# RWKV inputs: the values' convolution read from PSUM, turned values moved into the first step, key factors and copies on ScalarE

## The chip, the cores and the metric

The kernel runs on one core of one Trainium2 chip. The metric is the device time of one launch in microseconds (us). All data are float32; the large matrix products are made from operands that are split into a high and a low part (three products each).

The engines of a core are TensorE (PE in the profile, its weight loads PEld), VectorE (DVE), ScalarE (ACT), GpSimd (POOL) and SyncE (SP, which issues transfers). Each runs its own list of instructions in order and waits for semaphores. SBUF is the memory on the core, PSUM the memory with 8 banks that TensorE writes.

## The reference, cut to what matters

One layer of an encoder trunk over 1024 tokens: a combined projection feeds windowed attention, differential attention and a bidirectional RWKV-7 mixing; then an output projection, cross attention and a feed-forward part follow. The change touches only the inputs of the RWKV part:

```python
def rwkv7_bidir(c, conv, w0, w_up, a0, a_up, g_up, k_k, k_a, r_k, ln_g, ln_b):
    cp = jnp.pad(c, ((0, 0), (1, 1), (0, 0)))
    c = cp[:, :-2] * conv[0] + cp[:, 1:-1] * conv[1] + cp[:, 2:] * conv[2]
    r, k, v, wd, ad, gd = split_last(c.astype(f32), RWKV_SIZES)
    ...                                   # decay from wd, a = sigmoid(a0 + ad @ a_up)
    kk = heads(k * k_k)                   # then divided by its norm
    kd = heads(k * (1.0 + (a - 1.0) * k_a))
    ...
    def step(S, inp):                     # one scan per direction, outputs summed
        wt, kkt, kat, kt, vt, rt = inp
        S = (S * wt[..., None, :]
             - jnp.einsum('...vk,...k->...v', S, kkt)[..., :, None] * kat[..., None, :]
             + vt[..., :, None] * kt[..., None, :])
        return S, jnp.einsum('...vk,...k->...v', S, rt)
```

The convolution has three taps over time for each channel. The values v are the last channels of the projection to be made.

## The kernel before, in words

Activations lie with channels on partitions and time on the free axis: `CIN[:, c, 0:T+2]` is projected channel group c (128 channels, one pad column at each end), and `CV[:, c, :]` is the same memory two columns on, where the convolved result is written. Groups 4 and 5 are the values.

**The last projection job.** PE runs the input projection as 12 jobs (`NJ`), each four pieces of weights. The last, j = 11, makes the values in PSUM banks 0 to 3 (two banks for each group), while the last window-attention units run between its pieces. ACT then copies the four banks to `CIN` (`evac_proj`, L1008) and makes the exponentials of the decay (`decay_exp`, L1180, and L1197), and the sigmoids of the second direction (`r_sigmoids(1, ...)`, L1110), which read what PE makes in `r_inputs(1, ct)` (L2332).

**The convolution of the values.** DVE does `conv(6)` and `conv(7)`: for each group a multiplication by the first tap (L1631) and two fused multiply-adds (L1633, L1635), all 128x1024 from SBUF to SBUF. At the same time POOL does the first half of `kd_steps`: key factor (L739), times key (L740), and sigmoid times normalized key (L743).

**From there to the first step.** PE turns the values (`v_turned(q)`, q = 0 to 3, four 128x128 transposes each, L2447) into banks 6 and 7, and DVE copies each to `VT` (L1717), in its list between `first_keys(0, 0)` and `first_keys(1, 0)` (L1711 to L1713) and after the latter. `r_keys(ct, 0)` (L1705, L1706) closes DVE's preparation. PE then waits for all of `VT`, for `r_pre` (first_keys), for `r_kd_used` (r_keys), and for `mix_moved` 48, a 1 MB transfer of window outputs (`MIX<-OW`) that SP issues once ACT has finished the exponentials (`r_exp` 5).

**The steps.** 19 steps (`for p in range(STEPS)`) run a pipeline over 16 jobs (8 tiles of 128 tokens, two directions); in step p job p is `new`, job p-1 `mid`, p-2 `old`, p-3 `done`. PE's order for a new job is `gram` (L2460, then transposes L2509), `system`, `xq(new, 0)` (L2535 and L2460; it reads `VT`), `inverse(new, 0)`, `xq(new, 1)`. In step p = 0 there is only a new job, so the list is short; step 1 begins on PE with `inverse(mid, 1)`. DVE masks the Gram products (L1805) and the system (L1813, L1815), adds to the inverse (L1820), and has `first_keys(0, 1)` and `(1, 1)` in step 0. ACT copies (`keys_t` L1202, `sides` L1207, `xq` L1213). POOL makes `coupling` (L785), and has the second half of `kd_steps` in step 0. The preparation of the second direction is spread over steps 0 to 7 on DVE and POOL. Everything is hand ordered; nothing here is placed by a planner.

Banks: slots of the jobs use 0 to 5, `CHAIN` is bank 6 (used from step 3 on), `FRONT` is bank 7.

Of the kernel before, what the change touches and what calls it, by code (L numbers as in the profile page):

```python
# [55 lines left out]
def build(nc, io):  # L56
    out = io["out"]
    ctx = ExitStack()
    with ctx:
# [51 lines left out]
        KN = at("KN", 132, [2, T])  # L111
        KK = at("KK", 108, [2, T])
# [513 lines left out]
        def _(pool):  # L626
# [104 lines left out]
            pool.wait_ge(w_used, 4 * NJ)  # L731
            pool.memset(CIN[:, 4:6, 0:1], 0.0)
            pool.memset(CIN[:, 4:6, T + 1:T + 2], 0.0).then_inc(pads, 1)
            def kd_steps():

                pool.wait_ge(w_used, 4 * NJ)
                for t in (slice(0, 512), slice(512, T)):
                    for ct in range(2):
                        link(pool.tensor_scalar(KS[:, ct, t], S3_[:, ct, t], col(PTC_KA + ct), OKA[:, ct:ct + 1], ALU.mult, ALU.add))  # L739
                        link(pool.tensor_tensor(KS[:, ct, t], KS[:, ct, t], CV[:, 2 + ct, t], ALU.mult))  # L740
                        yield
                        pool.wait_ge(r_kk, ct + 1)
                        pool.tensor_tensor(S3_[:, ct, t], S3_[:, ct, t], KK[:, ct, t], ALU.mult).then_inc(r_kd, 1)  # L743
                        yield
# [152 lines left out]
        def _(act):  # L897
# [214 lines left out]

            def w_exps(u):
# [32 lines left out]
            for j in range(6, NJ):  # L1146
# [13 lines left out]
                if j == J_AK + 2:  # L1160
                    for n in range(W_FIRST - 1, NWU + 3):
                        w_place(n)
                evac_proj(j)
# [34 lines left out]
            r_sigmoids(1, range(4))  # L1198
# [32 lines left out]
            for p in range(STEPS):  # L1231
# [9 lines left out]
                if new:  # L1241
                    sides(new)
                if old:
                    inverse_t(old)
                if new:
                    xq(new, 0)
                if old:
                    wu(old)
# [4 lines left out]
                if new:  # L1253
                    xq(new, 1)
                if p == 2:
                    next(exps1[p])
# [228 lines left out]
        def _(dve):  # L1485
# [229 lines left out]
            def v_turned(q):  # L1715
                dve.wait_ge(r_vt, q + 1)
                dve.tensor_copy(VT[:, 2 * q:2 * q + 2, :], PS[:, 6 + q % 2, :].rearrange("p (t c) -> p t c", t=2)).then_inc(r_vte, 1)  # L1717
# [9 lines left out]
            dve.wait_ge(pads, 2)  # L1727
            conv(6)
            conv(7)
            first_keys(0, 0)  # L1730
            v_turned(0)
            v_turned(1)
            first_keys(1, 0)
            v_turned(2)
            v_turned(3)
# [402 lines left out]
        def _(pe):  # L2138
# [297 lines left out]
            pe.wait_ge(job_evac, 4 * NJ)  # L2436
# [3 lines left out]
            def v_turned(q):  # L2440
                pe.wait_ge(r_conv, 8)
                pe.wait_ge(w_mix, NWU)
                if q >= 2:
                    pe.wait_ge(r_vte, q - 1)
                for i in range(2):
                    for ct in range(2):
                        mm = pe.transpose(PS[:, 6 + q % 2, 2 * P * i + P * ct:2 * P * i + P * ct + P], CV[:, 4 + ct, (2 * q + i) * P:(2 * q + i + 1) * P], ID)  # L2447
                mm.then_inc(r_vt, 1)

            for q in range(NT // 2):  # L2450
                v_turned(q)
            pe.wait_ge(r_sig, 6)
            r_inputs(1, 1)
            pe.wait_ge(r_vte, NT // 2)
# [16 lines left out]
            def state_out(j):  # L2471

                t = kr(j.d)
                pe.wait_ge(c_z, (NCH - 1) * j.d + 2 * j.k + 1)
# [63 lines left out]
            def xq(j, l):  # L2538
# [6 lines left out]
                if l == 0:  # L2545
                    for ct, hp, c, rh, rc in blocks():
# [74 lines left out]
            for p in range(STEPS):  # L2621
# [13 lines left out]
                if new:  # L2635
                    system(new)
                if done and done.k:
# [12 lines left out]
                if new:  # L2650
                    xq(new, 0)
                if old:
                    wu(old)
# [12 lines left out]
                if new:  # L2666
                    xq(new, 1)
                if done:
# [357 lines left out]
```

## Time and profile before

| | us |
|---|---|
| median of 3 runs | 1669.22 |
| lowest to highest | 1665.13 to 1674.52 |
| the profiled execution, its time | 1664.04 |
| its span, first to last instruction | 1662.2 |

PE is busy for 1597.1 us of the span (96%), DVE for 811.1 (49%), POOL for 761.5 (46%), ACT for 733.6 (44%). The stage that the change touches lies between 498 us (the last projection matmul ends) and some 560 us from the span's start. Of the page's 40 slices one covers 499 to 540 us: in it PE's digit is 5, its lowest, and DVE's is 8. The granted clock of TensorE is given as a share of 2.4 GHz: 1.00 is 2.4 GHz, 0.50 is 1.2 GHz.

A row of the timeline is: start in us, duration in us (of the merged instructions), engine, line, operation, output<-inputs, shape, number of instructions, and in brackets the idle time of the engine just before and who ended it.

### The profile page before, as it was taken

The numbers are of one execution on the slowest core, as the hardware profiler recorded it, in microseconds if no ns is written. First come the engines' busy times: TensorE is split into PE (matmuls) and PEld (weight loads), VectorE is DVE, ScalarE is ACT, GpSimd is POOL, SyncE is SP. The second block draws the span as 40 slices with busy tenths as digits, with TensorE's granted clock in tenths as the row PEclk, the third lists the DMA queues.
The fourth block names the chain that finished last, engine by engine and source line by source line (L and its number), as shares of the span: only waits on it lengthen the run. The fifth ranks groups of instructions, "written<-read, shape, count | busy, mean of one in ns | idle before, by whom it ended". The sixth has DMA issues, their size and how long they took to land.

```text
span 1662.2 us, 31842 instructions
## 1 busy us (share of the span) xinstructions
PE 1597.1 (96%) x13137; PEld 1317.0 (79%) x13137; DVE 811.1 (49%) x1308; ACT 733.6 (44%) x1394; POOL 761.5 (46%) x682
## 2 busy tenths in 40 slices
PE   7999999999995999999999999999999999999998
PEld 5888888777774778877898877888888888888886
DVE  4104888427448766543522648443343344344336
ACT  5324888643663444433454744224323323322325
POOL 4221666121337733544464016547556556554651
PEclk9999999999997999999999999999999999999999
DMA  6110000221000010016333002012012101111203
GB/s 210 52 45 30 1 1 1 70 70 37 14 1 31 4 55 5 23 60 242 100 116 107 1 26 89 32 52 76 27 50 77 58 30 66 64 39 51 77 0 127
DMA packets 62734, 92.08 MB, mean 55 GB/s; under 512 B 4450, under 2 KB 45568, under 8 KB 62336
## 3 DMA queue, kind: packets, MB, share of 16 engines
q1 hardware_dynamic: 61728, 88.13, 15.7%
q0 software_dynamic: 864, 1.93, 0.5%
q8 instruction: 105, 1.72, 0.4%
q14 instruction: 37, 0.30, 0.1%
HBM read 82.70 MB, written 6.29 MB: 54 GB/s over the span
## 4 chain that ended last, share of the span: by engine, by line
PE 87%; DVE 7%; ACT 3%; issue 2%; POOL 1%; DMA 1%; SPq 0%; DVEq 0%; ACTq 0%; POOLq 0%
PE PS L2887 8%; PE PS L2888 8%; PE PS L2889 8%; PE PS L2460 7%; PE PS L2161 5%; PE PS L2162 5%; PE PS L2164 5%; PE PS L2894 4%; PE PS L2895 4%; PE PS L2896 4%; PE PS L2176 4%; PE PS L2178 3%; PE PS L2177 3%; PE PS L2260 3%; PE PS L2304 3%; PE PS L2535 2%
## 5 line engine op out<-in xcount | busy, mean ns | idle before, releaser
L639 POOL TENSOR_TENSOR WL<-RAW,WH 128x512 fp32r<-128x512 f32 x116 | 163.1, 1418 | 370.1 <-ACT WH L936 369.9
L2161 PE MATMUL PS<-HH,WH 128*128 128x512 f32 x416 | 165.2, 397 | 0.3 <-DVE SM L1541 0.3
L2106 DVE TENSOR_TENSOR X<-PS,X 128x512 f32<-128x512 f32 x160 | 110.6, 692 | 109.2 <-PE PS L2896 109.2
L842 POOL TENSOR_TENSOR WL<-WU_RAW,WH 128x512 fp32r<-128x512 f32 x60 | 77.3, 1296 | 188.6 <-ACT WH L919 188.5
L2162 PE MATMUL PS<-HL,WH 128*128 128x512 f32 x416 | 162.1, 390 | 0.0
L2894 PE MATMUL PS<-WH,FH 128*128 128x512 f32 x352 | 137.0, 389 | 1.7 <-DVE FL L2060 1.7
L2896 PE MATMUL PS<-WH,FL 128*128 128x512 f32 x352 | 137.0, 389 | 0.0
L2895 PE MATMUL PS<-WL,FH 128*128 128x512 f32 x352 | 136.9, 389 | 0.0
L2164 PE MATMUL PS<-HH,WL 128*128 128x512 f32 x416 | 133.5, 390 | 0.0
L936 ACT ACTIVATE WH<-RAW 128x512 fp32r<-128x512 f32 x117 | 71.4, 629 | 131.2 <-PE PS L2164 48.1
L2887 PE MATMUL PS<-HH,WH 128*128 128x512 f32 x320 | 124.5, 389 | 0.0
L2888 PE MATMUL PS<-HL,WH 128*128 128x512 f32 x320 | 124.5, 389 | 0.0
L2889 PE MATMUL PS<-HH,WL 128*128 128x512 f32 x320 | 124.5, 389 | 0.0
L785 POOL TENSOR_TENSOR s_LT<-s_G,CN 128x256 f32<-128x256 f32 x80 | 62.6, 791 | 97.0 <-PE PS L2460 58.4
L842 POOL TENSOR_TENSOR WL<-WG_RAW,WH 128x512 fp32r<-128x512 f32 x60 | 82.0, 1374 | 27.2 <-ACT WH L919 27.0
L2887 PE MATMUL PS<-QTR_R,WH 128*128 128x512 f32 x240 | 93.5, 389 | 0.7 <-ACT UP L1430 0.7
L2888 PE MATMUL PS<-QTR_R,WH 128*128 128x512 f32 x240 | 93.4, 389 | 0.0
L2889 PE MATMUL PS<-QTR_R,WL 128*128 128x512 f32 x240 | 93.4, 389 | 0.0
L1592 DVE CUSTOM_DVE_ANT_0 E__71<-PS,TAB 128x1024 f32<-128x1024 f32 x64 | 78.2, 1225 | 30.8 <-PE PS L2260 29.9
L2161 PEld LDWEIGHTS PS<-HH,WH 128*128 128x128 f32 x416 | 78.2, 188 | 17.5 <-issue 1.9
L2164 PEld LDWEIGHTS PS<-HH,WL 128*128 128x128 f32 x416 | 78.1, 188 | 16.7
L2162 PEld LDWEIGHTS PS<-HL,WH 128*128 128x128 f32 x416 | 78.2, 188 | 15.5 <-issue 0.2
(416 smaller groups left out, 3889.1 us busy)
## 6 DMA issues: line engine op xcount, KB each, us to landing
WD_RAW<-in_ffn_w_down SPq DMA_DIRECT2D x44, 256.0 KB, 2.6
RAW<-in_w_in SPq DMA_DIRECT2D x43, 256.0 KB, 2.9
WG_RAW<-in_ffn_w_gu SPq DMA_DIRECT2D x20, 512.0 KB, 4.2
WU_RAW<-in_ffn_w_gu SPq DMA_DIRECT2D x20, 512.0 KB, 4.5
RAW<-in_w_out SPq DMA_DIRECT2D x28, 256.0 KB, 2.8
XT<-in_x SPq DMA_DIRECT2D x8, 512.0 KB, 6.7
X<-in_x SPq DMA_DIRECT2D x8, 512.0 KB, 6.4
RAW<-in_x_wq SPq DMA_DIRECT2D x16, 256.0 KB, 2.6
```

Source lines behind the costliest of these rows:

```text
L639: pool.tensor_tensor(w_low, raw_at(p), w_high.bitcast(F32), ALU.subtract).then_inc(w_lo, 2 if p < N_VAL else 1)
L842: pool.tensor_tensor(w_low, quarter(kind, i, name), w_high.bitcast(F32), ALU.subtract).then_inc(w_lo, 1)
L2161: pe.matmul(where(ct, i), wh[:, k, c], ah(kt)[:, t0:t0 + n], start=first and starts(ct, i), stop=False, skip_group_check=True)
L2162: pe.matmul(where(ct, i), wh[:, k, c], al(kt)[:, t0:t0 + n], start=False, stop=False, skip_group_check=True)
L2164: mm = pe.matmul(where(ct, i), wl[:, k, c], ah(kt)[:, t0:t0 + n], start=False, stop=last, skip_group_check=True)
L2460: return pe.matmul(dst, lhsT, rhs, start=start, stop=stop, skip_group_check=True)
L2887: pe.matmul(dst, wh[:, k], bh[:, k], start=start and k == 0, stop=False, skip_group_check=True)
L2888: pe.matmul(dst, wh[:, k], bl[:, k], start=False, stop=False, skip_group_check=True)
L2889: mm = pe.matmul(dst, wl[:, k], bh[:, k], start=False, stop=k == 3, skip_group_check=True)
L2894: pe.matmul(PS[:, bank, :], FH[:, k, t], wh, start=k == 0, stop=False, skip_group_check=True)
L2895: pe.matmul(PS[:, bank, :], FH[:, k, t], wl, start=False, stop=False, skip_group_check=True)
L2896: return pe.matmul(PS[:, bank, :], FL[:, k, t], wh, start=False, stop=k == 1, skip_group_check=True)
```

## The change

- ACT no longer copies the values' banks to `CIN`. After the last job it makes, in this order: key factor (0, 0) into `KS` (an Identity activation with a scale and a bias column, 128x512), for each value group the first tap straight from its two banks into a new buffer `TMPV`, shifted by one column (128x1023), and key factor (1, 0). Then the exponentials as before; then key factors (0, 1) and (1, 1); then only the first two sigmoids of the second direction, and the copy of `v_turned(0)`.
- DVE does `conv_values(6)` and `(7)`: two fused multiply-adds for each group, which read the second and third taps' operand from PSUM, and a copy of the last column. It no longer multiplies by the first tap, and no longer copies `VT`.
- POOL's `kd_steps` lose the L739 operation and wait for ACT's factor instead. Its two pad memsets before go too.
- ACT copies `VT` (`v_copy`).
- PE waits for `r_conv` 8 ahead of `r_inputs(1, 0)` (it waited for the copies from the banks, `job_evac`), because the banks are now read until then. Ahead of the steps it turns only q = 0. `v_turned(1)`, `r_inputs(1, 1)`, `v_turned(2)` and `v_turned(3)` go into step p = 0, all through bank 6. The `r_vte` waits go to the first readers.
- ACT's list of step 0 takes `v_copy(1)` after `sides`, the sigmoids 2 and 3 and `v_copy(2)` after `xq(new, 0)`, and `v_copy(3)` after `xq(new, 1)`.

```diff
@@ POOL
-            pool.wait_ge(w_used, 4 * NJ)
-            pool.memset(CIN[:, 4:6, 0:1], 0.0)
-            pool.memset(CIN[:, 4:6, T + 1:T + 2], 0.0).then_inc(pads, 1)
...
-                        link(pool.tensor_scalar(KS[:, ct, t], S3_[:, ct, t], col(PTC_KA + ct), OKA[:, ct:ct + 1], ALU.mult, ALU.add))
-                        link(pool.tensor_tensor(KS[:, ct, t], KS[:, ct, t], CV[:, 2 + ct, t], ALU.mult))
+                        pool.wait_ge(r_act, 3 + ct + (2 if t.start else 0))
+                        pool.tensor_tensor(KS[:, ct, t], KS[:, ct, t], CV[:, 2 + ct, t], ALU.mult)
@@ ACT
+            def key_factor(ct, half):
+                t = slice(512 * half, 512 * half + 512)
+                act.activation(KS[:, ct, t], S3_[:, ct, t], ACT.Identity, bias=OKA[:, ct:ct + 1], scale=col(PTC_KA + ct)).then_inc(r_act, 1)
+
+            def v_copy(q):
+                act.wait_ge(r_vt, q + 1)
+                act.activation(VT[:, 2 * q:2 * q + 2, :], PS[:, CHAIN, :].rearrange("p (t c) -> p t c", t=2), ACT.Copy).then_inc(r_vte, 1)
...
+                if j == NJ - 1:
+                    act.wait_ge(w_used, 4 * NJ)
+                    act.wait_ge(r_conv, 6)
+                    key_factor(0, 0)
+                    for ct in range(2):
+                        act.activation(TMPV[:, ct, 1:T], PS[:, 2 * ct:2 * ct + 2, :].rearrange("p b t -> p (b t)")[:, 0:T - 1], ACT.Identity,
+                                       scale=col(PTC_CONV + CONV[6 + ct])).then_inc(job_evac, 2)
+                    key_factor(1, 0)
+                    continue
...
-            r_sigmoids(1, range(4))
+            key_factor(0, 1)
+            key_factor(1, 1)
+            r_sigmoids(1, range(2))
+            v_copy(0)
...
+                if p == 0:
+                    v_copy(1)
                 if old:
                     inverse_t(old)
                 if new:
                     xq(new, 0)
+                if p == 0:
+                    r_sigmoids(1, range(2, 4))
+                    v_copy(2)
...
                 if new:
                     xq(new, 1)
+                if p == 0:
+                    v_copy(3)
@@ DVE
-            def v_turned(q):
-                dve.wait_ge(r_vt, q + 1)
-                dve.tensor_copy(VT[:, 2 * q:2 * q + 2, :], PS[:, 6 + q % 2, :].rearrange("p (t c) -> p t c", t=2)).then_inc(r_vte, 1)
+            def conv_values(n):
+                c = CONV[n]
+                made, tmp = PS[:, 2 * (c % 2):2 * (c % 2) + 2, :].rearrange("p b t -> p (b t)"), TMPV[:, c % 2, :]
+                dve.wait_ge(job_evac, 4 * (NJ - 1) + 2 * (c % 2) + 2)
+                link(STT(tmp, made, col(PTC_CONV + 8 + c), tmp, ALU.mult, ALU.add))
+                STT(CV[:, c, 0:T - 1], made[:, 1:T], col(PTC_CONV + 16 + c), tmp[:, 0:T - 1], ALU.mult, ALU.add)
+                dve.tensor_copy(CV[:, c, T - 1:T], tmp[:, T - 1:T]).then_inc(r_conv, 1)
...
-            dve.wait_ge(pads, 2)
-            conv(6)
-            conv(7)
+            dve.wait_ge(w_pv, NWU)
+            link(dve.memset(TMPV[:, :, 0:1], 0.0))
+            conv_values(6)
+            conv_values(7)
             first_keys(0, 0)
-            v_turned(0)
-            v_turned(1)
             first_keys(1, 0)
-            v_turned(2)
-            v_turned(3)
@@ PE
-            pe.wait_ge(job_evac, 4 * NJ)
+            pe.wait_ge(r_conv, 8)
             pe.wait_ge(w_nm, NWU)
             r_inputs(1, 0)
...
-            for q in range(NT // 2):
-                v_turned(q)
-            pe.wait_ge(r_sig, 6)
-            r_inputs(1, 1)
-            pe.wait_ge(r_vte, NT // 2)
+            v_turned(0)
             pe.wait_ge(r_pre, 2)
...
                 if new:
                     system(new)
+                if p == 0:
+                    v_turned(1)
...
                 if new:
                     xq(new, 0)
+                if p == 0:
+                    pe.wait_ge(r_sig, 6)
+                    r_inputs(1, 1)
+                    v_turned(2)
...
                 if new:
                     xq(new, 1)
+                if p == 0:
+                    v_turned(3)
```

## Rows read from the trace of the kernel before

**Rows 1.** The page: the chain that ended last, share of the span by engine.
```profile
PE 87%; DVE 7%; ACT 3%; issue 2%; POOL 1%; DMA 1%; SPq 0%; DVEq 0%; ACTq 0%; POOLq 0%
```

**Rows 2.** The chain that ended last, in order of time (start, us, what).
```profile
497.62 0.47 PE PS L2164 x2
...
499.65 0.77 DVE TMP L1631
...
517.17 1.29 issue
```

**Rows 3.** Timeline of DVE: one operation alone, then from the convolutions to the keys.
```profile
476.58 1.27 DVE L1633 SCALAR_TENSOR_TENSOR TMP<-CIN,SM,TMP 128x1024 f32<-128x1024 f32 x1
...
500.44 1.99 DVE L1633 SCALAR_TENSOR_TENSOR TMP<-CIN,SM,TMP 128x1024 f32<-128x1024 f32 x1
...
508.08 2.17 DVE L1635 SCALAR_TENSOR_TENSOR CIN<-CIN,SM,TMP 128x1024 f32<-128x1024 f32 x1
...
511.68 1.32 DVE L1717 COPY VT<-PS 128x512 f32<-128x512 f32 x2
...
517.55 0.69 DVE L1706 TENSOR_TENSOR BKt<-S__99,BKt 128x512 f32<-128x512 f32 x1
```

**Rows 4.** Timeline of PE: inputs, turned values, step 0 and the head of step 1.
```profile
500.23 1.99 PE L2332 MATMUL PS<-CIN,WA 64*128 64x512 f32 x8 [2.15 <-ACT CIN L1008]
510.30 1.97 PE L2447 MATMUL PS<-CN,CIN 128*128 128x128 f32 x8 [8.08 <-DVE CIN L1635]
...
514.38 2.79 PE L2332 MATMUL PS<-CIN,WA 64*128 64x512 f32 x8
518.46 1.10 PE L2460 MATMUL PS<-KR,BKt 64*64 64x128 f32 x32 [1.29 <-issue]
519.49 0.66 PE L2509 MATMUL PS<-CN,BKt 128*128 128x128 f32 x4
...
522.86 0.69 PE L2535 MATMUL PS<-CN,s_Q 128*128 128x128 f32 x2 [0.92 <-DVE s_Q L1815]
...
525.44 0.65 PE L2460 MATMUL PS<-s_XQ 64*64 64x32 f32 x16 [0.82 <-ACT s_XQ L1213]
...
528.38 0.65 PE L2460 MATMUL PS<-s_XQ 64*64 64x32 f32 x16 [0.61 <-ACT s_XQ L1213]
528.83 1.96 PE L2460 MATMUL PS<-KR,BKt 64*64 64x128 f32 x32
530.73 1.11 PE L2509 MATMUL PS<-CN,BKt 128*128 128x128 f32 x4
```

**Rows 5.** Timeline of ACT after the last projection job.
```profile
498.11 2.06 ACT L1008 ACTIVATE CIN<-PS 128x512 f32<-128x512 f32 x4 [1.29 <-PE PS L2164]
...
503.82 0.28 ACT L1197 ACTIVATE SM<-S__98 128x32 f32<-128x32 f32 x1
504.12 1.28 ACT L1110 ACT_TABLE_LOAD   x1
```

**Rows 6.** Timeline of POOL: beside the convolutions, and in step 0.
```profile
499.87 1.49 POOL L740 TENSOR_TENSOR KS<-KS,CIN 128x512 f32<-128x512 f32 x1
...
521.77 0.77 POOL L739 TENSOR_SCALAR KS<-S__99,SM 128x512 f32<-128x512 f32 x1
```

**Rows 7.** Busy time by stretch: us, engines' busy time (instructions), PEclk, DMA share, GB/s.
```profile
506.00:508.00 2.00, 0.00 (x0) 0.00 (x0) 2.00 (x1) 1.53 (x2) 1.92 (x2) 0.50 1.03 395
...
516.00:518.00 2.00, 1.17 (x6) 0.19 (x2) 1.93 (x4) 0.78 (x1) 0.00 (x0) 0.99 0.00 0
...
528.00:530.00 2.00, 1.62 (x40) 1.62 (x44) 0.71 (x2) 0.33 (x1) 1.92 (x2) 0.50 0.00 0
```

**Rows 8.** DVE operations that read one operand from PSUM: a timeline row, a page's group.
```profile
742.67 1.23 DVE L1905 SCALAR_TENSOR_TENSOR YY<-PS,YY 128x1024 f32<-128x1024 f32 x1 [1.44 <-PE PS L2685]
...
L2106 DVE TENSOR_TENSOR X<-PS,X 128x512 f32<-128x512 f32 x160 | 110.6, 692 | 109.2 <-PE PS L2896 109.2
```

**Rows 9.** DMA issues from 480 to 560 us: KB each, median us to landing.
```profile
MIX<-OW SPq DMA_DIRECT2D x1, 1024.0 KB, 4.6
```

More of the change, by code:

```diff
@@ L111, in build @@
         KN = at("KN", 132, [2, T])
+        TMPV = at("TMPV", 132, [2, T])
         KK = at("KK", 108, [2, T])
@@ L2440, in v_turned @@
             def v_turned(q):
-                pe.wait_ge(r_conv, 8)
                 pe.wait_ge(w_mix, NWU)
-                if q >= 2:
-                    pe.wait_ge(r_vte, q - 1)
+                if q:
+                    pe.wait_ge(r_vte, q)
                 for i in range(2):
                     for ct in range(2):
-                        mm = pe.transpose(PS[:, 6 + q % 2, 2 * P * i + P * ct:2 * P * i + P * ct + P], CV[:, 4 + ct, (2 * q + i) * P:(2 * q + i + 1) * P], ID)
+                        mm = pe.transpose(PS[:, CHAIN, 2 * P * i + P * ct:2 * P * i + P * ct + P], CV[:, 4 + ct, (2 * q + i) * P:(2 * q + i + 1) * P], ID)
                 mm.then_inc(r_vt, 1)
-            for q in range(NT // 2):
-                v_turned(q)
-            pe.wait_ge(r_sig, 6)
-            r_inputs(1, 1)
-            pe.wait_ge(r_vte, NT // 2)
+            v_turned(0)
             pe.wait_ge(r_pre, 2)
@@ L2473, in state_out @@
                 t = kr(j.d)
+                if j.g == 0:
+                    pe.wait_ge(r_vte, NT // 2)
                 pe.wait_ge(c_z, (NCH - 1) * j.d + 2 * j.k + 1)
@@ L2545, in xq @@
                 if l == 0:
+                    if j.d == 0:
+                        pe.wait_ge(r_vte, t // 2 + 1)
                     for ct, hp, c, rh, rc in blocks():
```

## The prediction

> **What bounds the kernel now.** I read the page first: the chain that ended last is 87% TensorE [rows 1], so an edit on the other engines counts only where PE stands still for them. Then the chain in order of time: PE's last projection matmul ends at 498.1 us and the first Gram product of the steps starts at 518.46 [rows 2, 4]; in the 20.4 us between, the chain runs over ACT's first two bank copies and then over DVE, from 499.65 on. The reader is to see that nothing but DVE bounds this stretch: its timeline has no wait from 499.65 to 518.24, where the last `r_keys` operation ends (517.55 + 0.69) [rows 3], and PE begins 0.2 us behind it (the "issue" of the chain [rows 2] ends there). In PE's own timeline r_inputs and the turned values lie inside that wait, with 8.08 us of idle time before the latter [rows 4]. PE has to do 2.0 + 2.0 + 1.9 + 2.8 us of small work there, none of it last.
>
> **Part 1: the convolutions.** Before, DVE needs 499.65 to 510.25 for both groups, 10.6 us. Alone on the machine a fused multiply-add took 1.27 us, beside POOL's key operations 1.99 to 2.17 [rows 3, 6]. After, four of them remain, each with one operand from PSUM. The nearest rows for such a form are 1.23 us for the same operation and shape, and a mean of 692 ns over 160 operations of 128x512, while POOL is busy for nearly half of the span [rows 8]; so I take 1.25, and 0.1 for each column copy and its gap: 2.65 for a group, 5.3 for both. The upper bound is that they are held up by POOL as the old ones were: 4 x 0.9 = 3.6 us more; the lower is 4 x 1.23 and nothing for the column copies, 0.4 less. POOL's next operations, which now begin with L740, then run beside them.
>
> The SBUF page of the Trainium skill (SBUF — State Buffer, its part on the shared port pair) says that a DVE instruction with at most one SBUF input outside the two-port modes doesn't contend with GpSimd, and one with two does. The trace agrees for the old form (1.27 against 1.99 to 2.17); for the new one no row of this stage shows it. By that page the sum stays as here; without it, it would be that of rival B.
>
> **When they can start.** ACT begins at 498.11 [rows 5] with a key factor (128x512 from SBUF). Four bank copies of that size take 2.06 us, so one occupies about 0.5; the first tap of 1023 columns is about 1.0, twice a 512 copy, and ends its tail 0.1 later. So the first tap is there at 498.15 + 0.5 + 1.1 = 499.8 (before, DVE began at 499.65), the second at 500.8, before DVE wants it. `conv_values` runs from 499.85 to 505.2 (before 510.25). A bound for the activations: nothing less to 0.2 us more each for the two column operands, so up to 0.4 later.
>
> **Part 2: to the first Gram product.** Behind the convolutions DVE has two `first_keys` and two `r_keys`. Of the stretch 510.28 to 518.24 the four copies of `VT` take 1.32 for two [rows 3], 2.5 us in slots; the rest, 5.5 us, stays. Its inputs are there: the exponentials come 1.1 us later than before (ACT's three us in place of 1.9), still by 505.2, and POOL's first two key pairs, without L739, by about 504. DVE ends at 505.2 + 5.5 = 510.7, the Gram product starts at 511.0: **7.4 us earlier**.
>
> What must be hidden behind it: PE now waits for `r_conv` 8 (505.2) ahead of `r_inputs(1, 0)`; only `v_turned(0)` and the first Gram product queue behind that wait, and ACT's first sigmoids wait for it. PE has then been idle since 498.1. Before, the clock stood at 0.50 in 506:508 after PE had stopped at 502.2, and was back at 0.99 in 516:518 with work since 510.30 [rows 7, 4]. So I count both at 0.50: `r_inputs` 1.99 doubled less its tail, 3.7, and four transposes 0.98 (half of 1.97 for eight [rows 4]): 505.25 + 4.7 = 510.0, hidden by 1 us. The transfer `MIX<-OW` is issued when the exponentials are done, 503.82 + 0.28 [rows 5] plus 1.1 = 505.2, lands 4.6 us later [rows 9] at 509.8: hidden by 1.2 us, and it is next to be late. SP has nothing else queued that is wanted here. ACT's sigmoids 0 and 1 and `v_copy(0)` run from 509.0 to 511.8; `keys_t` needs ACT later than that.
>
> **Part 3: step 0.** PE's list gets three `v_turned` and `r_inputs(1, 1)`. Cost at 0.50: 3 x 0.98 = 2.9 for the turned values; `r_inputs` 2.0 at full clock to 3.7 at half, I take the 2.8 of the row where the clock changes [rows 4]: 5.7 in all. Cover: the waits at the places where they stand, 0.92, 0.82 and 0.61 us [rows 4], 2.35. So 3.4 us come onto the path. The first Gram product of 32 costs 1.96 at half clock (528.83) and 1.10 at full (518.46) [rows 4]; before it ran at full, now I count half: 0.9. Together 4.3 (between 2.6, all at full clock and the Gram product as before, and 6.1, with `r_inputs` at 3.7 and each 16-matmul group and transpose pair of the step's head slower too). ACT's added copies and sigmoids lie beside PE's added work: its list has 1.2 to 3.5 us of idle time between operations here, and the one that PE waits for, `xq(new, 1)`, comes after sigmoids that end during `inverse` and `xq`. POOL loses two L739 (0.77 and more) [rows 6], no path before. Step 1 then begins 7.4 - 4.3 = 3.1 us earlier than 528.38, at 525.3.
>
> **Part 4: step 1.** Before it ran at clock 0.50 [rows 7], after a step 0 in which PE had stood idle for 3.6 us in pieces. Now step 0 is dense from `xq(new, 0)` on. If step 1 is at full clock, its Gram product saves 0.86, its four transposes 0.45 (1.11 against 0.66 [rows 4]) and the small groups until DVE's next operation about 0.4: **1.7 us**. Bounds 0 and, with the same for step 2, 3.5. Beyond these steps nothing is changed.
>
> **Sum.** 7.4 - 4.3 + 1.7 = 4.8 us earlier, and all that follows is bound by PE with transfers well ahead, so the gain arrives at the end. The profiled execution took 1664.04 (span 1662.2), so it would be 1659.2. The median of the runs shown is 5.2 above that execution, and the result will be such a median: 1669.2 - 4.8 = **1664.4**.
>
> **Rivals.**
> A, the likeliest, 0.60: the sum above, 1664.4; by the bounds of parts 3 and 4 between 1661.0 and 1668.
> B, not faster, 0.15: POOL and the new multiply-adds hold each other up at DVE, at 2.17 us each in place of 1.25. `r_conv` 8 comes at 508.8, `r_inputs` and `v_turned(0)` at half clock end at 513.5, DVE at 514.4: the Gram product is only 3.8 us earlier, step 0 costs up to 6.1 more, step 1 gives back at most 1. So 1.3 us slower, 1670.5. For it: the four old operations were all held up [rows 3]. Against: rows 8. It decides against the change from 0.9 us for each operation on.
> C, more, 0.15: step 0 at full clock from early on (2.6 in place of 4.3), steps 1 and 2 both at full clock (3.5), and 0.9 from POOL and DVE holding each other up less there: 7.4 - 2.6 + 3.5 + 0.9 = 9.2, so 1660.0.
> D, something hidden becomes late, 0.10: `MIX<-OW` or the `VT` copies. If ACT needs a table load for the new activation and one back to the exponentials, 1.28 each [rows 5], the first tap comes 1.3 later, the exponentials 2.6, the transfer lands at 512.4 and the Gram product waits for it: 1.4 of the 7.4 are lost, and step 0 waits for late sigmoids for about 1 more: gain 2.4, 1666.8.
> The page ScalarE: Activation LUTs of the Trainium skill (Table sets) says that identity and copy are in every set, by which D's loads don't occur; no row before the steps shows Identity.
>
> **How the numbers follow.** The cases lie between 1660.0 and 1670.5. The three runs before spread from 1665.1 to 1674.5, and the result is a median of such, so I add 3 to 4 us below: 1656 to 1671. A difference of 0.5% (8.3 us) is about what a measurement of this kernel can tell from no change. Cases A, B and D are all within it by their sums; C alone is over it. With the scatter of both medians, A gives a quarter of its chance to "faster": 0.15 + 0.10 of C, in all 0.27. Slower by over 8.3 us follows from no case, only from the scatter on B: 0.04. The rest, 0.69, is within.
>
> **What would show it.** Right: DVE's four fused multiply-adds at 1.2 to 1.3 us; the first Gram product near 511 with DVE's `r_keys` just before it; PE's first operation of step 1 near 525; clock 1.00 in the two us behind that. Wrong: multiply-adds near 2 us (B); the Gram product waiting for DMA or a table load at the new activation (D); a Gram product at 511 and a step 1 that begins after 527, which would say that step 0's added PE work was priced too low; or a gain at 560 us that is gone at the end of the steps.

## The result, and the profile after

| | before | after |
|---|---|---|
| median of the series (6 runs each) | 1665.19 us | 1657.79 us |
| lowest to highest | 1664.52 to 1674.52 | 1656.48 to 1660.28 |
| span of the profiled execution | 1662.2 | 1655.5 |

The ratio is 0.9941 with a 95% interval of 0.9924 to 0.9959. Two later series of the same kernel gave 0.9924 (0.9897 to 0.9952) and 0.9936 (0.9914 to 0.9959). The change makes the kernel some 10 us faster by the ratios, 7.4 us by the two medians of the table and 6.7 us by the two profiled spans. I had forecast 4.8 us.

The timeline of DVE after, where [rows 3] was before (start in us, duration in us, engine, line, operation):

```profile
499.97 1.28 DVE L1744 SCALAR_TENSOR_TENSOR TMPV<-PS,SM,TMPV 128x1024 f32<-128x1024 f32 x1 [3.40 <-ACT TMPV L1174]
501.29 1.28 DVE L1745 SCALAR_TENSOR_TENSOR CIN<-PS,SM,TMPV 128x1023 f32<-128x1023 f32 x1
502.49 0.14 DVE L1746 COPY CIN<-TMPV 128x1 f32<-128x1 f32 x1
...
505.06 0.14 DVE L1746 COPY CIN<-TMPV 128x1 f32<-128x1 f32 x1
...
509.96 0.69 DVE L1731 TENSOR_TENSOR BKt<-S__100,BKt 128x512 f32<-128x512 f32 x1
```

Four fused multiply-adds at 1.28 us and no wait until 510.65: as worked out. The timeline of PE after, for [rows 4]:

```profile
505.26 3.78 PE L2358 MATMUL PS<-CIN,WA 64*128 64x512 f32 x8 [7.26 <-DVE CIN L1746]
508.98 1.11 PE L2472 MATMUL PS<-CN,CIN 128*128 128x128 f32 x4
510.75 1.10 PE L2481 MATMUL PS<-KR,BKt 64*64 64x128 f32 x32 [0.66 <-DVE BKt L1731]
...
514.18 0.66 PE L2472 MATMUL PS<-CN,CIN 128*128 128x128 f32 x4
...
516.47 1.99 PE L2358 MATMUL PS<-CIN,WA 64*128 64x512 f32 x8
...
521.25 0.63 PE L2472 MATMUL PS<-CN,CIN 128*128 128x128 f32 x4 [0.62 <-ACT VT L1117]
521.81 0.43 PE L2481 MATMUL PS<-s_XQ 64*64 64x32 f32 x16
522.07 1.08 PE L2481 MATMUL PS<-KR,BKt 64*64 64x128 f32 x32
...
533.77 0.69 PE L2558 MATMUL PS<-CN,s_Q 128*128 128x128 f32 x2 [3.11 <-DVE s_Q L1846]
```

The first Gram product starts at 510.75 (before 518.46) right behind DVE. In step 0 the turned values cost 0.66 each and `r_inputs(1, 1)` 1.99, both the times of the full clock, and the Gram product takes 1.10. Step 1 begins at 521.81 (before 528.38). The first two rows show PE's inputs and the first turned values before it: at half clock, and done at 510.09, 0.7 us before they would be late. The stretches, for [rows 7] (us, busy time and instructions of PE, PEld, DVE, ACT, POOL, then PEclk, DMA share, GB/s):

```profile
506.00:508.00 2.00, 2.00 (x8) 0.68 (x4) 1.97 (x5) 1.98 (x3) 0.00 (x0) 0.50 0.56 209
...
510.00:512.00 2.00, 1.34 (x35) 1.10 (x35) 0.67 (x2) 1.70 (x3) 0.00 (x0) 0.97 0.04 8
...
522.00:524.00 2.00, 2.00 (x62) 1.66 (x58) 1.39 (x4) 0.74 (x2) 1.92 (x2) 1.00 0.03 8
...
534.00:536.00 2.00, 2.00 (x50) 1.67 (x53) 0.29 (x1) 0.49 (x1) 1.92 (x3) 0.50 0.04 8
```

The clock is back at 2.4 GHz at 510.1 and stays there to 530.6, where before it had fallen at 522.9, inside step 0. It falls just as PE's long wait for DVE in step 1 begins (3.11 us in the row of 533.77). That wait isn't what made it fall: in x1, the same kernel, the clock fell at 528.4, ahead of it, after six us in which PE had been busy for 4.9.

Step 0 as one stretch, from the first Gram product to the head of step 1: the kernel before, the changed kernel, and x5 (an experiment below).

```profile
518.46:528.38 9.92, 6.28 (x136) 4.61 (x136) 7.89 (x11) 3.06 (x5) 7.08 (x7) 0.72 0.01 3
510.75:521.81 11.06, 8.49 (x156) 5.62 (x156) 7.95 (x11) 6.22 (x10) 8.26 (x7) 1.00 0.01 1
518.28:528.28 10.00, 8.35 (x164) 6.67 (x165) 7.45 (x11) 3.17 (x5) 7.15 (x7) 1.00 0.01 3
```

PE stood idle in it for 3.64 us before (9.92 less 6.28), 2.57 us after and 1.65 us in x5. ACT, for [rows 5]:

```profile
498.05 0.81 ACT L1113 ACTIVATE KS<-S__100,SM 128x512 f32<-128x512 f32 x1 [1.30 <-PE PS L2190]
498.76 2.10 ACT L1174 ACTIVATE TMPV<-PS,SM 128x1023 f32<-128x1023 f32 x2
...
506.92 1.28 ACT L1108 ACT_TABLE_LOAD   x1
```

No table load stands before the Identity operations. The key factor with its two column operands takes 0.81.

To follow the gain further I take the start of DVE's mask of each job's Gram product (L1805 before, L1831 after). Before: 519.69, 530.86, 545.33, 557.05 for jobs 0 to 3, and 693.35 for job 15. After: 511.99, 523.22, 537.29, 548.48 and 685.41. The gain is 7.70, 7.64, 8.04, 8.57 and 7.94 us. At ACT's next table load (717.43 before, 710.62 after) it is 6.81 us, and all but 0.1 of that reaches the end. So 1.1 us go in the last steps of the pipeline; in one of them PE has a stop of 0.50 us after (before its row of 693.35) that it doesn't have before, and for which the profile names no reason.

### The profile page after: what moved, and what is told of

Read it like the earlier page. It is cut to its first block, busy times and chain, and to the rows that moved or that the text cites. A ratio compares the mean times of both kernels' runs of the same rounds, so it can differ in the third digit from the quotient of the medians.

```text
span 1655.5 us, 31835 instructions
## 1 busy us (share of the span) xinstructions
PE 1594.0 (96%) x13137; PEld 1313.3 (79%) x13137; DVE 802.1 (48%) x1305; ACT 738.1 (45%) x1400; POOL 754.3 (46%) x676
## 3 DMA queue, kind: packets, MB, share of 16 engines
q8 instruction: 105, 1.72, 0.4%
## 4 chain that ended last, share of the span: by engine, by line
PE 88%; DVE 6%; ACT 3%; issue 2%; DMA 1%; POOL 1%; SPq 0%; DVEq 0%; ACTq 0%
PE PS L2920 8%; PE PS L2921 8%; PE PS L2922 8%; PE PS L2481 7%; PE PS L2187 5%; PE PS L2190 5%; PE PS L2188 5%; PE PS L2927 5%; PE PS L2929 5%; PE PS L2928 5%; PE PS L2202 4%; PE PS L2204 4%; PE PS L2203 4%; PE PS L2286 3%; PE PS L2330 3%; PE PS L2558 2%
```

## The experiments

The times are medians; each ratio is to the kernel before in the same series. An interval below is the time from one job's mask to the next, read as above: a step of the pipeline. The first experiment repeats the changed kernel as a base.

**x1, the changed kernel again.** 

> The changed kernel itself, as the base of the others on this chip. Both theories: 6.5 to 8.5 us less than the kernel before (1657 against 1665).

Measured 1659.33 us, 0.9924 (0.9897 to 0.9952); the kernel before had 1671.78 in this series. The first Gram product started at 510.30, step 1 at 521.36.

**x2, PE's inputs early.** Is the clock back in step 0 because `r_inputs(1, 0)` has moved to just before it?

```diff
+            pe.wait_ge(w_nm, NWU)
+            pe.wait_ge(w_mix, NWU)
+            r_inputs(1, 0)
             pe.wait_ge(r_conv, 8)
-            pe.wait_ge(w_nm, NWU)
-            r_inputs(1, 0)
...
```

> The changed kernel, but r_inputs(1, 0) runs right after the last projection job (first-kind results in banks 6 and 7 in place of 2 and 3, so it need not wait for the convolutions). Theory 1 (the late r_inputs is what brings the clock back to full at 510 us): the first Gram product still starts near 510.8, but at clock 0.50; step 0, from there to the head of step 1, takes 13.5 to 15 us in place of 11.1, and the whole is 2 to 4 us slower than the changed kernel. Rival (step 0 is cheap because its additions lie in waits at either clock): step 0 takes 11 to 12 us and the total is within 1 us of the changed kernel.

Measured 1658.23 us, 0.9928 (0.9904 to 0.9953), the same as x1. PE's timeline of x2:

```profile
509.30 1.09 PE L2474 MATMUL PS<-CN,CIN 128*128 128x128 f32 x4 [9.55 <-ACT KR L1108]
510.56 1.98 PE L2483 MATMUL PS<-KR,BKt 64*64 64x128 f32 x32 [0.18 <-DVE BKt L1731]
...
517.15 1.99 PE L2358 MATMUL PS<-CIN,WA 64*128 64x512 f32 x8
```

The first Gram product does run at half clock (1.98), but the clock is back right behind it, and all that was added to step 0 still runs at full clock. Step 0 took 11.9 us, from 510.56 to 522.44. Theory 1 is wrong but for that 0.8 us. The rival's numbers fit (step 0 within 11 to 12 us, the total within 1.1 us of x1), but not its words "at either clock": what was added ran at full clock here too.

**x3, the turned values and `r_inputs(1, 1)` ahead of step 0.**

```diff
...
-            v_turned(0)
+            for q in range(NT // 2):
+                v_turned(q)
+            pe.wait_ge(r_sig, 6)
+            r_inputs(1, 1)
+            pe.wait_ge(r_vte, NT // 2)
...
```

> The changed kernel, but all four turned values and r_inputs(1, 1) stand ahead of step 0 as before, with ACT doing the copies through one bank. Theory 1 (moving them into step 0 is worth what they cost ahead of it, less 1 us): v_turned with its copy about 1.3 us each, four in a row from 509, then r_inputs 2 us: the Gram product starts near 517 and the total is 4 to 5 us slower than the changed kernel. Rival (they would be hidden behind DVE's keys): within 1 us.

Measured 1667.75 us, 0.9981 (0.9966 to 0.9997), 8.4 above x1. The timeline of PE:

```profile
511.49 0.82 PE L2467 MATMUL PS<-CN,CIN 128*128 128x128 f32 x4 [2.21 <-ACT VT L1117]
513.09 1.09 PE L2467 MATMUL PS<-CN,CIN 128*128 128x128 f32 x4 [0.78 <-ACT VT L1117]
...
515.98 3.28 PE L2353 MATMUL PS<-CIN,WA 64*128 64x512 f32 x8
519.19 1.10 PE L2480 MATMUL PS<-KR,BKt 64*64 64x128 f32 x32
```

Ahead of the steps the same work waits for ACT's copies, one bank after the other, and runs at half clock: the Gram product starts at 519.19, 8.9 us after that of x1. In step 0 it had cost 1.1. The clock then fell at 525 in the bare step 0 of x3 and was 0.50 in step 1, as in the kernel before. So in this form the move is worth 8.4 us, more than the 4 to 5 that theory 1 gave it. But the form is a bad one for work ahead of the steps: the kernel before has two banks and copies by DVE, x3 one bank and copies by ACT, for which PE waits 2.21, 0.78 and 0.78 us. How much of the gain the move brings against the old form was not measured, and 8.4 and the 4.3 of x4 don't add up to the whole.

**x4, the convolution from SBUF.** The copies by ACT, the pads and DVE's six operations are back, the rest is as changed.

```diff
...
-            conv_values(6)
-            conv_values(7)
+            dve.wait_ge(pads, 2)
+            conv(6)
+            conv(7)
```

> The changed kernel, but the values' banks are copied to SBUF by ACT and convolved there by DVE as before; the key factors stay on ACT, the turned values in step 0. Theory 1 (half of the gain is the convolution): the six convolution operations take 9 to 10 us in place of 5.2, as POOL's products stand beside them, so the Gram product starts 4 to 5 us later than in the changed kernel and the total is 4 to 5 us slower. Rival (with the key factors gone from POOL the two no longer hold each other up): 6.8 us for the convolutions, 2 us slower in all.

Measured 1663.67 us, 0.9965 (0.9947 to 0.9982), 4.3 above x1: theory 1. DVE's timeline:

```profile
500.23 1.58 DVE L1656 TENSOR_SCALAR TMP<-CIN,SM 128x1024 f32<-128x1024 f32 x1 [10.94 <-ACT CIN L1009]
501.85 2.18 DVE L1658 SCALAR_TENSOR_TENSOR TMP<-CIN,SM,TMP 128x1024 f32<-128x1024 f32 x1
504.06 2.17 DVE L1660 SCALAR_TENSOR_TENSOR CIN<-CIN,SM,TMP 128x1024 f32<-128x1024 f32 x1
506.27 0.75 DVE L1656 TENSOR_SCALAR TMP<-CIN,SM 128x1024 f32<-128x1024 f32 x1
507.06 1.28 DVE L1658 SCALAR_TENSOR_TENSOR TMP<-CIN,SM,TMP 128x1024 f32<-128x1024 f32 x1
508.38 1.28 DVE L1660 SCALAR_TENSOR_TENSOR CIN<-CIN,SM,TMP 128x1024 f32<-128x1024 f32 x1
```

POOL's products ended at 505.2. The group beside them took 6.0 us, the group behind them 3.4. The form that reads PSUM took 1.28 beside the same products. The Trainium skill's page SBUF — State Buffer (Who interferes with whom) says that a DVE instruction with two SBUF inputs contends with a GpSimd instruction that reads SBUF, and that one with at most one SBUF input, outside the two-port modes, doesn't. The traces agree: 2.17 to 2.18 us beside POOL's products for the first, 1.28 for the second.

**x5, the kernel before with step 0 filled.** Transposes of the identity into a bank that nobody reads, at the three places where the changed kernel has its additions: 4, 20 and 4.

```diff
...
+                if p == 0:
+                    for n in range(20):
+                        pe.transpose(PS[:, CHAIN, P * (n % 4):P * (n % 4) + P], ID, ID)
...
```

> The kernel before, with transposes of the identity into the idle bank 6 at the three places of step 0 where the changed kernel does its own work (4, 20 and 4); their results are not used. Theory 2 (what keeps TensorE's clock at full through step 0 and step 1 is that the additions fill PE's waits there, not what they compute): step 0 takes about 11 us in place of 9.9, the granted clock stays at 1.00 to step 1, where the Gram product of 32 takes 1.10 in place of 1.96, and DVE's mask of the second Gram product comes 0 to 0.5 us later than without filling; the total is within 1 us of the kernel before. Rival (the clock follows from when PE's late inputs are done): the clock falls in step 0 as before, 1 to 3 us slower.

Measured 1666.59 us, 0.9986 (0.9974 to 0.9999): not slower for 28 transposes more. PE's timeline:

```profile
518.28 1.10 PE L2460 MATMUL PS<-KR,BKt 64*64 64x128 f32 x32 [1.17 <-issue]
...
523.68 2.40 PE L2657 MATMUL PS<-CN 128*128 128x128 f32 x20
...
528.28 0.43 PE L2460 MATMUL PS<-s_XQ 64*64 64x32 f32 x16
528.53 1.08 PE L2460 MATMUL PS<-KR,BKt 64*64 64x128 f32 x32
...
536.13 0.43 PE L2460 MATMUL PS<-s_Q,s_LT 64*64 64x32 f32 x16 [2.11 <-POOL s_LT L785]
```

This is the cleanest look at the step that failed. 3.7 us of PE work (0.66, 2.40 and 0.66) went into step 0, and it took 10.0 us (518.28 to 528.28) against 9.92 in the kernel before: the clock did not fall at 522.9, the small groups ran at full clock, and the second Gram product took 1.08. Theory 2 holds.

The same can be read in all 18 profiled executions, from the first Gram product to the head of step 1:

| step 0 | executions | us | PE idle, us | clock in it | clock in the 2.5 us behind it |
|---|---|---|---|---|---|
| not filled | before, x8, x10, x15, x3 | 9.7 to 10.0 | 3.6 to 4.1 | 0.72 to 0.82 | 0.50 |
| filled with idle transposes | x5, x12 | 10.0, 10.3 | 1.7, 2.0 | 1.00 | 1.00 |
| filled with the moved work | the changed kernel's first, x1, x4, x6, x11, x16 | 10.7 to 11.1 | 2.3 to 2.6 | 1.00 | 1.00 |
| the same, part of it at half clock | x2, x7, x9, x13, x14 | 11.9 to 12.6 | 1.8 to 2.6 | 0.83 to 0.92 | 1.00 |

In the last row the clock was late in coming back, except in x13, where it fell at 516.1, inside a filled step 0, and came back at 519.4. So filling the waits makes it likely that a full clock is kept through the step (it fell in one of thirteen, against all five unfilled), not certain.

But the second mask of x5, 1.2 us sooner, led only to a longer interval behind it (16.16 us in place of 14.47): PE now waited 2.1 us for POOL's coupling.

**x6, the key factors back on POOL.** `key_factor` out of ACT, the L739 operation back in `kd_steps`; else as changed.

> The changed kernel, but the key factors are made by POOL (L739 back), not by ACT. Theory 2: ahead of the steps nothing waits for POOL's keys (done by 504 to 506, wanted at 508), and the first taps come 0.8 us earlier without the key factor ahead of them, so the first Gram product starts 0.7 us earlier; in step 0 POOL has 1.6 to 2.5 us more, which delays the coupling before xq(new, 1) by about 1 us. Total within 1 us of the changed kernel. Rival (the key factors carry part of the gain, POOL being late in steps 0 and 1): 1.5 to 3 us slower.

Measured 1661.63 us, 0.9948 (0.9935 to 0.9962). The Gram product started at 509.95, 0.8 us sooner than in the changed kernel, and the same 2.1 us wait for POOL as in x5 appeared in step 1:

```profile
525.25 0.44 PE L2554 MATMUL PS<-CN,s_Q 128*128 128x128 f32 x2 [0.69 <-DVE s_Q L1837]
527.79 0.65 PE L2477 MATMUL PS<-s_Q,s_LT 64*64 64x32 f32 x16 [2.11 <-POOL s_LT L783]
```

The interval there was 15.49 us against 14.07. So the key factors on ACT are worth 1.4 us in that step and cost 0.8 ahead of it. In the medians x6 is 2.3 above x1 and 1.4 above x16, within what these intervals can tell.

**x7, one scan of step 1 later on DVE.** It is in what PE's 3.11 us wait is for.

```diff
-        DVE_PREP = {1: "ABC", 2: "A", 3: "ABCD", 4: "ABCD", 5: "D", 6: "ABCD", 7: "ABC"}
+        DVE_PREP = {1: "ABD", 2: "A", 3: "ABCD", 4: "ABCD", 5: "D", 6: "ABCD", 7: "ABC"}
```

> The changed kernel, with the third scan of the second direction's decay moved on DVE from before inverse(mid, 3) of step 1 to behind it. Theory 2: the 2.6 to 3.1 us wait of PE in step 1 shrinks by the 1.7 us of the scan, the clock then stays at 1.00 into step 2, whose Gram product takes 1.10 in place of 1.96; 2 to 3 us faster than the changed kernel. Rival (the scan only moves and delays DVE's next mask): within 0.5 us.

Measured 1660.0 us, 0.9939 (0.9917 to 0.9962): no gain in all. The interval fell from 14.07 to 12.44 and PE's wait from 3.11 to 1.46, as expected. The clock didn't follow: it still fell, at 532.3, and step 2's Gram product took 1.96, not 1.10. And the interval of job 8 was 15.68 us, where the other 17 profiled executions have 10.9 to 14.0. PE's timeline there:

```profile
604.80 0.60 PE L2481 MATMUL PS<-KR,CIN 64*64 64x128 f32 x11
609.01 0.69 PE L2481 MATMUL PS<-KR,CIN 64*64 64x128 f32 x5 [3.62 <-issue]
```

and the stretches around it:

```profile
604.00:606.00 2.00, 1.40 (x59) 1.16 (x56) 0.87 (x4) 0.49 (x1) 0.15 (x1) 1.00 0.98 410
606.00:608.00 2.00, 0.00 (x0) 0.00 (x0) 0.00 (x0) 0.00 (x0) 0.00 (x0) 0.85 0.92 385
608.00:610.00 2.00, 0.99 (x7) 0.66 (x7) 0.24 (x1) 0.00 (x0) 0.00 (x0) 0.50 0.10 41
```

All engines stand still within one Gram product while the 2 MB transfer `MIX<-mix_spill` runs at a DMA share of 0.98 and 0.92; the clock falls for the next steps too. In the changed kernel the same stop is 1.98, 1.43 and 1.97 us (first execution, x1, x16).

**x8, the kernel before again.** 

> The kernel before, profiled once more on this chip, to see how much its stage from 498 us to the end of the steps differs between executions. Theory 2: 0 to 3 us, at the places where the clock falls and rises; the first mask at 519.7 within 0.5 us.

One execution of 1666.99 us, span 1665.1: 2.9 longer than the first. The first four masks come 0.7 us sooner throughout, with the same intervals; the three intervals from job 7 on are 1.9 us longer in sum, with a stop of 1.70 us at the place where the first execution has one of 0.33.

**x9 and x10, the transfer in four pieces**, in the changed kernel and in the kernel before.

```diff
-            sp.dma_start(MIX[:, 0:4], SPILL[:, :, :]).then_inc(mix_moved, 16)
+            for k in range(4):
+                if k:
+                    sp.wait_ge(y_add, 5 + k)
+                sp.dma_start(MIX[:, k:k + 1], SPILL[:, k:k + 1, :]).then_inc(mix_moved, 16)
...
```

> The changed kernel, with the 2 MB transfer MIX<-mix_spill (601 to 607 us) cut into four of 512 KB, the later three issued one job apart. Theory 3 (while that transfer holds all DMA engines, at a share of 0.96, no engine gets its next instructions, so all stand idle for 1 to 6.7 us in jobs 8 and 9; this is most of the scatter between executions): the intervals between the masks of jobs 7, 8 and 9 fall to 11.2 to 11.7 us, the total is 1.5 to 3 us less than the changed kernel and its runs lie closer together. Rival (the idle time there comes from the second direction's inputs being late): no change beyond 0.5 us.

> The kernel before, with the same cut of the transfer. Theory 3: the intervals of jobs 7, 8 and 9 at 11.2 to 11.7 us, 1 to 4 us less than the kernel before, and the distance to the kernel of x9 is what the change itself is worth without this scatter: 6 to 8 us. Rival: no change.

Measured 1665.17 us, 0.9983 (0.9965 to 1.0), and 1673.47 us, 1.0023 (1.0007 to 1.0039): both worse by some 4 to 6 us. In x9 PE stopped three times, each in the Gram product of the step in which a piece ran:

```profile
608.75 0.44 PE L2484 MATMUL PS<-KR,CIN 64*64 64x128 f32 x5 [1.98 <-issue]
622.71 0.44 PE L2484 MATMUL PS<-KR,CIN 64*64 64x128 f32 x6 [1.01 <-issue]
635.52 0.45 PE L2484 MATMUL PS<-KR,CIN 64*64 64x128 f32 x7 [1.59 <-issue]
```

A fourth stop, of 1.82 us, ended at 648.7, in the transposes behind the Gram product. The cure fails, the link is stronger: the stops follow the pieces to new steps. x10 and x11 have four each too, of 0.60 to 1.82 us, while at the second to fourth place the kernels with one transfer stop for some 0.2 us. But the first stop of x9 lies behind its piece, with no packet on any DMA engine and no engine of the core at work:

```profile
606.80:608.70 1.90, 0.00 (x0) 0.00 (x0) 0.00 (x0) 0.00 (x0) 0.00 (x0) 1.00 0.00 0
```

So what holds up the core then is not that the DMA engines are full at that time, as theory 3 has it. (The last piece also came too late: ACT waited 1.53 us for it ahead of its first copy of MIX at 646.8. That part of the loss is the experiment's own.) The distance between the two kernels, 8.3 us, is just above the 6 to 8 expected.

**x11, x9 with the later scan.** 

> The kernel of x9 with DVE's third scan of step 1 behind inverse(mid, 3) as in x7. Theory 3 (x7 lost its gain of 1.5 us in step 1 to the transfer): 0.8 to 2 us less than x9. Rival (the scan is in the way wherever it stands): the same as x9.

Measured 1661.42 us, 0.9957 (0.9941 to 0.9973), 3.8 below x9, more than the 0.8 to 2 expected. The interval of step 1 was 12.43 in place of 14.07, which accounts for 1.6 of it; in the profiled pair another 0.9 comes from step 0, which was at full clock here and partly at half in x9.

**x12, x5 with the key factors on ACT.** 

> The kernel before, with step 0 filled by transposes as in x5 and ACT making the key factors in place of POOL. Theory 2b (a full clock in step 1 pays only where POOL's coupling is in time, and the key factors kept it late: 2.1 us of PE's idle time in step 1 of x5 and x6): the interval from the second mask to the third falls from 16.2 us (x5) to 14.0 to 14.5, the total is 1.5 to 2.5 us below x5. Rival (POOL was late for another reason): as x5.

Measured 1664.84 us, 0.9976 (0.9959 to 0.9993), 1.8 below x5. The interval fell to 13.51 us, more than the 14.0 to 14.5 expected, and the wait for POOL to 0.54; but the next interval was 14.83 in place of 11.51, with the clock at 0.50 from 536 to 553. Theory 2b is right on the wait; the total carries more than that one step.

**x13 and x14, the transfer in 16 chained pieces** of 128 KB, without and with the later scan.

```diff
+            for k in range(16):
+                if k:
+                    sp.wait_ge(mix_moved, 48 + 16 * k)
+                t = slice(256 * (k % 4), 256 * (k % 4) + 256)
+                sp.dma_start(MIX[:, k // 4, t], SPILL[:, k // 4, t]).then_inc(mix_moved, 16)
...
```

> The changed kernel, with the 2 MB transfer MIX<-mix_spill in 16 pieces of 128 KB, each issued when the one before has landed, so that it takes some 40 us at a small DMA share. Theory 3b (the stall of PE comes from full DMA engines, a piece of 128 KB is too short to hold up an instruction fetch; in x9 each 512 KB piece still did): PE's issue stalls in jobs 8 and 9 fall from 1.4 to 2.0 us to below 0.6, the intervals there to 11.2 to 11.7, and the total is 1.5 to 2.5 us below the changed kernel. Rival (PE would stand there anyway, at the same place of its program): stalls as before.

> The kernel of x13 with the third scan of step 1 later, as in x7. Theory 3b: x7's 1.6 us in step 1 arrive at the end; 1 to 2 us below x13, some 3 us below the changed kernel. Rival: as x13.

Measured 1658.75 us, 0.9933 (0.9912 to 0.9954), and 1660.28 us, 0.9942 (0.992 to 0.9964). The stop at the same place of the program is short in x13, and 0.33 us in x14:

```profile
607.37 0.44 PE L2485 MATMUL PS<-KR,CIN 64*64 64x128 f32 x5 [0.60 <-issue]
```

The intervals of jobs 8 and 9 were 12.1 and 11.7 us (13.5 and 11.2 in the first execution of the changed kernel, 12.9 and 11.2 in x1, 13.5 and 13.2 in x16), and the interval of job 12 was 12.5 in place of 11.4, because ACT waited for the last pieces:

```profile
642.39 1.06 ACT L1250 ACTIVATE HH<-MIX 128x1024 fp32r<-128x1024 f32 x1 [1.77 <-DMA MIX<-mix_spill]
```

Whether the chain is what shortens the stop isn't shown: with the transfer in one piece the stop at this place was 0.33 us in the kernel before, 0.60 in x2 and in x6 and 0.88 in x15, and 1.4 to 3.6 in others. The chain's late end takes something back, a flaw of my edit. A better place for the transfer was not tried. Neither total reached what was expected (1.5 to 2.5 and some 3 us below the changed kernel; measured 1.5 below x16 and the same as it), and x14's 1.6 us of step 1 are not seen in its median.

**x15, the kernel before with only the key factors on ACT.** 

> The kernel before, with only the key factors moved from POOL to ACT. Theory 2b: the first mask stays at 519.7 (DVE's convolutions still bound the stretch; 0.5 us sooner at best from less contention), and the two intervals behind it lose 1 to 1.5 us as POOL is nearer in time: 1 to 2 us below the kernel before. Rival (worth nothing without the full clock of step 1): within 0.5 us.

Measured 1667.44 us, 0.9986 (0.9973 to 1.0). The interval of step 1 lost 1.0 us (13.44), as theory 2b has it; the next one was 14.83 in place of 11.72, again with the clock at half. The total, 0.14% below the kernel before, is at the edge of what can be told.

**x16, the changed kernel once more.** 

> The changed kernel again, as the base of this series: by the two earlier series 0.992 to 0.994 of the kernel before.

Measured 1660.2 us, 0.9936 (0.9914 to 0.9959). Its profiled span is 1660.4, 4.9 above the first one of the same kernel. Of that, 3.7 us arise in the interval behind step 1 (14.85 against 11.19), the rest mostly in job 9. The clock says why:

```profile
534.00:536.00 2.00, 2.00 (x49) 1.67 (x51) 0.29 (x1) 0.49 (x1) 1.92 (x3) 0.50 0.04 8
...
544.00:546.00 2.00, 2.00 (x42) 1.34 (x39) 0.11 (x1) 1.30 (x2) 0.73 (x1) 0.50 0.00 0
546.00:548.00 2.00, 2.00 (x111) 2.00 (x108) 1.12 (x3) 1.56 (x2) 1.53 (x2) 0.81 0.00 0
```

After the same wait, with PE busy without a gap from 534 on, the clock was back at 546.7 here and at 537.4 in the first execution. A stay of 12 us or more at half clock under work is in x6, x12 and x15 too.

## Why the prediction was right or wrong

**Part 1, the convolutions: right.** 5.15 us (499.97 to 505.12) against 5.3; four operations at 1.28, not held up by POOL. x4 gives its worth: 4.3 us. (By the terms given, 2 x 1.25 and 0.1, a group adds up to 2.6 and not 2.65; nothing hangs on it.)

**Part 2, the first Gram product: right.** 7.7 us sooner against 7.4. Both hidden pieces held by less than 1 us: PE's inputs ended at 510.09 (510.0 forecast), and `MIX<-OW`, issued at 505.56 in place of 505.2 since each key factor took 0.81, was waited for by SP until about 510.2.

**Part 3, step 0: wrong, and this is the step that failed.** I had 4.3 us for its growth; it was 1.1 (11.06 against 9.92). I took the clock of the old step 0, which was half for much of it, and multiplied the new work by it. Term by term:

- The moved work: 5.7 us forecast, 3.6 measured, since it ran at full clock.
- The first Gram product at half clock: 0.9 forecast, nothing measured.
- The rest of step 0's work: put at no change, 1.4 us less measured (PE's busy time grew by only 2.2 us for 3.6 us of new work). What had run at half clock before now ran at full.
- The waits as cover: 2.35 forecast, 1.1 measured (idle time 3.64 before, 2.57 after). This term was too kind: a new wait of 0.62 us for ACT's copy of the turned values came, and of the one of 0.92 us only 0.3 was covered.

5.7 + 0.9 - 2.35 gave 4.3; 3.6 - 1.4 - 1.1 gives the 1.1. The old clock fell because PE had stood idle in that step, and the new work removed that cause: x5 shows it alone, with the same amount of idle transposes in the kernel before and a step 0 that is no longer, and the five unfilled and thirteen filled executions agree. x2 shows that where PE's inputs stand is worth at most 0.8 us of it. There is luck in the 1.1: in five of the eleven executions with the moved work part of step 0 was at half clock, and it took 11.9 to 12.6 us, a growth of 2.0 to 2.7.

The lower bound of 2.6, "all at full clock", was wrong by its own rows as well: it still had the turned values at 0.98 each, their price at half clock [rows 4]. With the 0.66 that four transposes take at full clock it would have been 1.6, rival A's lower bound 1660.0 and rival C 1659.0.

**Part 4, step 1: right.** From the head of step 1 to the third mask the gain grew from 6.57 to 8.04 us, 1.5 against 1.7. The mechanism was right too: the second Gram product took 1.08 in place of 1.96. x5, x6 and x12 add what the prediction gave too little room: this part needs POOL relieved as well. With L739 on POOL the faster PE only waits 2.1 us for the coupling. Step 2 gave nothing of the further 1.8 us of the upper bound; its Gram product again took 1.96 (535.26).

**Sum.** By the profiled pair 6.7 us against 4.8, of which +3.2 come from part 3, +0.3 from part 2, -0.2 from part 4, and -1.4 from all that follows. By the series it is more: 1665.19 to 1657.79, 1671.78 to 1659.33, 1670.34 to 1660.2, the ratios 0.992 to 0.994. What one execution shows of a kernel is uncertain by 3 to 5 us: x8 and x16, each the same kernel as its first profile, were 2.9 and 4.9 us longer, by the length of a clock dip and by the stops at the spill transfer. The profiled execution of the kernel before, 1664.04, was at the lower end of its runs. I worked the sum at its level and then took it off a median of 1669.2; the result, 1657.8, lies 3.2 below rival A's lower bound and within my stated range of 1656 to 1671. The kernel before has runs at 1672 to 1674 that the changed one has no match for. None of them was profiled, but their granted clock is on record: in the series of x1, the runs at 1671.6 to 1674.4 have 0.985 to 0.988 over the whole span, those at 1665.0 to 1667.4 have 0.989 to 0.991, and the changed kernel 0.991 to 0.994. An estimate from these: 0.005 of a span of 1670 us is 8 us if PE is busy while the clock is at half, about the distance of the two groups. So it is likely that the slow runs have longer dips of the clock; where they lie, and why the changed kernel has fewer, is open.

**Rivals.** B is refuted by the 1.28 us, D by the missing table load and the transfer's 0.6 us of slack. C, with 0.15, had one of the mechanisms, step 0 at full clock; its step 2 at full clock didn't come. A smaller slip: 0.15 and 0.10 add up to 0.25, and for the 0.27 of "faster" there is no other term.

No variant is measurably below the changed kernel. x7, x13 and x14 are faster than the kernel before, but not than x1 and x16.

## What to carry to other kernels

Before pricing work that moves into a stretch with a low TensorE clock, ask why the clock is low: if PE's own waits made it so, filling them costs less than the row at half clock says, because the work that is already there gets faster too; in x5 it cost nothing. Then name the next engine in that stretch; in step 1 of x5 and x6 a faster PE only waited for POOL, until POOL had lost its key factors. And when an effect is a few us, profile the kernel before twice: one execution differs from the next by as much.

## What the runs showed of the hardware

- A full clock was kept through step 0 by work without use: with 28 idle transposes in PE's waits (x5, x12) the granted clock was 1.00 where it had fallen to 0.50 without them, and the step took 10.0 us against 9.92.
- The clock can stay at 1.2 GHz for 12 us with PE busy all the time (x16, 534 to 546), where in other executions it came back 3.6 to 5.7 us after PE had taken up work again at this place (first execution, x1, x2, x7). What makes the difference is open. It can also fall under work: at 528.4 in x1, after six us with PE busy for 4.9.
- Around a transfer of 2 MB at a DMA share of mostly 0.7 to 1.1 PE stood for 0.3 to 3.6 us inside a group of independent matrix products, for nothing that the profile names. Pieces of 512 KB gave a stop each, of 0.6 to 2.0 us (x9, x10, x11); 128 KB in a chain 0.6 and 0.3, which is no less than single transfers gave at times. In x5 and x12, whose PE list has 28 transposes more, the stop (1.87 and 1.32 us) comes at another place of the program. That instructions come late is a likely reading, since they are loaded by DMA (q8 in the page: 105 packets, 1.72 MB); but the stop of x9 with no packet under way needs more than full DMA engines. The cause is open.
